# Splitting the gate step of a chunked linear-attention stage into an early key half and a late query half, with the weight products spread evenly

**Profile.** One profiled execution on the slowest core, in us unless ns is written; L12 is line 12 of the kernel. 1 busy time (PEld: TensorE's weight loads), 2 busy tenths in 40 slices (PEclk: granted clock), 3 DMA queues, 4 the chain that ended last, 5 costly groups with the idle time before them and its releaser, 6 DMA issues. The chain is left out here.

```text
span 2380.9 us, 39569 instructions
## 1 busy us (share of the span) xinstructions
PE 2270.3 (95%) x12602; PEld 2076.6 (87%) x12602; DVE 1700.0 (71%) x2516; ACT 1002.8 (42%) x1957; POOL 1205.3 (51%) x1251
## 2 busy tenths in 40 slices
PE   7998999999999988999999999999999988999997
PEld 6988788988879876899999998899999987999996
DVE  6467756366563665888989888766766777878886
ACT  4544363333534444444444446333333335444443
POOL 2653643214333263878787775444444454554552
PEclk9998999999999999999999999999999999999999
DMA  3543536534457565544444456544444447555553
GB/s 123 194 153 111 189 142 215 179 111 164 146 195 226 159 225 205 202 169 161 164 150 164 170 214 243 176 155 154 145 141 154 154 164 248 189 198 196 184 193 108
DMA packets 264595, 412.73 MB, mean 173 GB/s; under 512 B 14108, under 2 KB 186993, under 8 KB 264497
## 3 DMA queue, kind: packets, MB, share of 16 engines
q1 hardware_dynamic: 264497, 411.45, 51.0%
HBM read 313.24 MB, written 98.16 MB: 173 GB/s over the span
## 5 line engine op out<-in xcount | busy, mean ns | idle before, releaser
L1610 PE MATMUL ps<-xo,wq 128*128 128x384 f32 (+1 forms) x1848 | 600.2, 325 | 23.6 <-POOL wq L996 5.2
L1611 PE MATMUL ps<-xo,wq 128*128 128x384 f32 (+1 forms) x1848 | 599.1, 324 | 0.0
L1612 PE MATMUL ps<-xo,wq 128*128 128x384 f32 (+1 forms) x1848 | 598.9, 324 | 0.0
L2458 DVE TENSOR_TENSOR resid<-resid,ps 128x512 f32<-128x512 f32 (+1 forms) x728 | 477.5, 681 | 73.7 <-PE ps L1612 44.9
L996 POOL TENSOR_TENSOR wq<-wu_raw,wq 128x256 fp32r<-128x256 f32 x396 | 378.2, 977 | 106.9 <-ACT wq L1108 106.9
L1610 PEld LDWEIGHTS ps<-xo,wq 128*128 128x128 f32 x1848 | 350.5, 190 | 46.3 <-issue 18.7
L1611 PEld LDWEIGHTS ps<-xo,wq 128*128 128x128 f32 x1848 | 351.1, 190 | 20.1
L1612 PEld LDWEIGHTS ps<-xo,wq 128*128 128x128 f32 x1848 | 351.4, 190 | 0.0
L2475 DVE SCALAR_TENSOR_TENSOR up_y<-up_u,params,up_y 128x768 f32<-128x768 f32 (+1 forms) x264 | 288.3, 1092 | 51.3 <-ACT up_y L1152 31.6
L516 POOL TENSOR_TENSOR wq<-wu_raw,wq 128x256 fp32r<-128x256 f32 x174 | 145.4, 858 | 307.6 <-ACT wq L1229 307.6
L1610 PE MATMUL ps<-wd_hi,hid_hi 128*128 128x512 f32 x704 | 276.0, 392 | 10.3 <-DVE resid L2458 10.3
(11 more groups left out here) (246 smaller groups left out, 4248.2 us busy)
## 6 DMA issues: line engine op xcount, KB each, us to landing
wq<-w_ops SPq DMA_DIRECT2D x176, 512.0 KB, 4.4
wu_raw<-in_w_up_dram SPq DMA_DIRECT2D x89, 512.0 KB, 4.0
w_ops<-wq SPq DMA_DIRECT2D x88, 512.0 KB, 2.6
wq<-m_ops SPq DMA_DIRECT2D x80, 512.0 KB, 3.8
wd_raw<-in_w_down_dram SPq DMA_DIRECT2D x66, 512.0 KB, 5.3
wu_raw<-in_w_in_dram SPq DMA_DIRECT2D x40, 512.0 KB, 4.8
m_ops<-wq SPq DMA_DIRECT2D x40, 512.0 KB, 3.2
x_in<-in_x_prompt_dram SPq DMA_DIRECT2D x32, 512.0 KB, 5.0
```

The lines of the kernel that those rows point to most:

```text
L1610: pe.matmul(out, lh, rh, start=(first and n == 0), stop=False, skip_group_check=skip)
L1611: pe.matmul(out, ll, rh, start=False, stop=False, skip_group_check=skip)
L1612: last = pe.matmul(out, lh, rl, start=False, stop=end, skip_group_check=skip)
L2458: last = dve.tensor_tensor(resid[0:m, t, s], resid[0:m, t, s], ps[0:m, bank, :], ALU.add)
```

**Old kernel.**

| | before |
|---|---|
| time, median of 3 runs | 2382.63 us (2378.74 to 2384.35) |
| the profiled execution: time / span | 2382.63 us / 2380.9 us |
| PE (TensorE matmul) busy | 2270.3 us (95%) |
| DVE (VectorE) busy | 1700.0 us (71%) |
| ACT (ScalarE) busy | 1002.8 us (42%) |
| POOL (GpSimd) busy | 1205.3 us (51%) |

**Computes.**

```python
logg = log_sigmoid(gr @ w_alpha + b_alpha) / 16
b = cumsum(logg, axis=3)                  # inside a chunk
b_last = b[:, :, :, -1:, :]
qt = q * exp(b)
kt = k * exp(-b)
kd = k * exp(b_last - b)
att = where(mask, einsum('nbhik,nbhjk->nbhij', qt, kt), 0)
o_intra = einsum('nbhij,nbhjv->nbhiv', att, v)
ds = einsum('nbhck,nbhcv->nbhkv', kd, v)
decay = exp(b_last[:, :, :, 0, :])
# over the chunks:  s_start = s;  s = decay * s + ds
o = o_intra + einsum('nbhik,nbhkv->nbhiv', qt, s_start)
o = rmsnorm(o, g_gla); y_gla = o * silu(r)
```

**Change tried.** A fourth step, U, stands between X and Y of each full tile that has a next one. It takes the next tile's gate sums, which leave step Y. The exponentials that follow (`gate_exps` on ScalarE) are cut in two: in U only the copy of the sums to `b_cum` and the keys' exponential; in Y, behind the state update, the queries' two exponentials and the decay, now read from the copy in SBUF instead of PSUM (`query_exps`). VectorE's `decays` is cut the same way into `key_decays` (U) and `query_decays` (Y). The 31 products are dealt out evenly over the steps instead of 5:7:4. Waits are added for the buffers that are now written earlier.

```diff
--- before.py
+++ after.py
@@ -64,8 +64,6 @@
 AT_GATE, AT_SUMS, AT_SCORES = (0, 6), (1, 5), (4, 2)
 
 LEFT = 6
-
-STEP_SHARE = {"X": 5, "Y": 7, "Z": 4}
 
 SCORES_TO_OUTPUTS = 2
 
@@ -401,7 +399,7 @@
                 "p_done": NP * NPAIR, "r1_read": NPAIR, "r2_read": NPAIR, "r3_read": NPAIR,
                 "c11_read": NPAIR, "c12_read": NPAIR, "c21_read": NPAIR, "c22_read": NPAIR,
                 "u_done": 2, "y_first": CJ, "conv_step": 2 * CJ, "y_done": 2, "pre": nt, "pre_b": nt,
-                "soft": 3 * nt, "lg": nt, "cum": nt, "cum_read": nt, "dist": nt, "k_end_exp": nt, "qk_exp": nt,
+                "soft": 3 * nt, "lg": nt, "cum": nt, "cum_read": nt, "dist": nt, "k_end_exp": nt, "q_exped": nt, "qk_exp": nt,
                 "att_done": nt, "att_read": nt, "turned": nt, "turned_read": nt, "d1": nt, "d2": full,
                 "state0": nt, "state1": full, "o_squared": nt, "o_mean": nt, "o_rs": 2 * nt, "gla_step": nt,
                 "gla_y": nt, "y_hi": nch * HEADS + CJ, "y_lo": nch * (HEADS - 2) + CJ, "y_lo_first": 2 * nch,
@@ -554,7 +552,9 @@
         def mix_events(b):
 
             products = [(p, i) for p in range(NPAIR) for i in range(NP)]
-            steps = [(s, t) for t in range(TILES[b]) for s in ("XYZ" if tile_cols(b, t)[1] == P else "XZ")]
+
+            steps = [(s, t) for t in range(TILES[b]) for s in ("XUYZ" if tile_cols(b, t)[1] == P else "XZ")
+                     if s != "U" or t + 1 < TILES[b]]
             out, g = [], products.index(AT_SCORES) + 1 + SCORES_TO_OUTPUTS
             for p, i in products[:g]:
                 out.append(("G", p, i))
@@ -563,7 +563,7 @@
             rest = len(products) - g - LEFT
             for n, step in enumerate(steps):
                 out.append(step)
-                upto = len(products) - LEFT - rest + sum(STEP_SHARE[s] for s, _ in steps[:n + 1]) * rest // sum(STEP_SHARE[s] for s, _ in steps)
+                upto = len(products) - LEFT - rest + (n + 1) * rest // len(steps)
                 out += [("G",) + product for product in products[g:upto]]
                 g = upto
             return out + [("G",) + product for product in products[g:]]
@@ -1282,15 +1282,21 @@
                     m = tile_cols(b, t)[1]
                     b_ps = ps[:, B_GATE, 0:2 * P].rearrange("p (q c) -> p q c", q=2)
                     mix.wait(act, "cum", t + 1)
+
+                    mix.wait(act, "q_exped", t)
                     mix.wait(act, "dist", t)
+                    mix.wait(act, "att_done", t)
                     act.activation(b_cum[:, :, 0:m], b_ps[:, :, 0:m], ACT.Copy)
-
-                    act.activation(q_exp[0:HK, :, 0, 0:m], b_ps[0:HK, :, 0:m], ACT.Exp, scale=1 / TAU)
-                    act.activation(q_exp[HK:P, :, 1, 0:m], b_ps[HK:P, :, 0:m], ACT.Exp, scale=1 / TAU)
+                    mix.inc(act.activation(k_exp[:, :, 0:m], b_ps[:, :, 0:m], ACT.Exp, scale=-1 / TAU), "cum_read")
+
+                def query_exps(t):
+                    m = tile_cols(b, t)[1]
+                    mix.wait(act, "cum_read", t + 1)
                     mix.wait(act, "state0", t)
                     mix.wait(act, "state1", min(t, BTS[b] // P))
-                    act.activation(decay[:, :, 0:m // CHUNK], b_ps[:, :, CHUNK - 1:m:CHUNK], ACT.Exp, scale=1 / TAU)
-                    mix.inc(act.activation(k_exp[:, :, 0:m], b_ps[:, :, 0:m], ACT.Exp, scale=-1 / TAU), "cum_read")
+                    act.activation(q_exp[0:HK, :, 0, 0:m], b_cum[0:HK, :, 0:m], ACT.Exp, scale=1 / TAU)
+                    act.activation(decay[:, :, 0:m // CHUNK], b_cum[:, :, CHUNK - 1:m:CHUNK], ACT.Exp, scale=1 / TAU)
+                    mix.inc(act.activation(q_exp[HK:P, :, 1, 0:m], b_cum[HK:P, :, 0:m], ACT.Exp, scale=1 / TAU), "q_exped")
 
                 def k_end_exp(t):
                     m = tile_cols(b, t)[1]
@@ -1390,6 +1396,7 @@
                         continue
                     if ev[0] == "S":
                         gate_exps(0)
+                        query_exps(0)
                     if ev[0] == "C":
                         turned_copy(0)
                     t = ev[1]
@@ -1399,11 +1406,14 @@
                             log_gate(t + 1)
                         if tile_cols(b, t)[1] == CHUNK:
                             o_square(t)
+                    if ev[0] == "U":
+                        gate_exps(t + 1)
                     if ev[0] == "Y":
+                        if more:
+                            k_end_exp(t + 1)
                         o_square(t)
-                    if ev[0] == ("Y" if tile_cols(b, t)[1] == P else "X") and more:
-                        gate_exps(t + 1)
-                        k_end_exp(t + 1)
+                        if more:
+                            query_exps(t + 1)
                     if ev[0] == "Z":
                         o_rs(t)
                         if more:
@@ -1739,6 +1749,7 @@
 
                 def scores(t):
                     m = tile_cols(b, t)[1]
+                    mix.wait(pe, "cum_read", t + 1)
                     mix.wait(pe, "qk_exp", t + 1)
                     mix.wait(pe, "att_read", t)
                     for h in range(HEADS):
@@ -1809,10 +1820,10 @@
                         outputs_1(t)
                         if more:
                             gate_product(t + 1)
+                    if ev[0] == "U":
+                        gate_sums(t + 1)
                     if ev[0] == "Y":
                         outputs_2(t)
-                        if more:
-                            gate_sums(t + 1)
                     if ev[0] == "Z":
                         mean_squares(t)
                         if more:
@@ -2160,22 +2171,28 @@
 
                     mix.inc(dve.scalar_tensor_tensor(lg[0:m, :], lg[0:m, :], 0.0, soft[0:m, :], ALU.min, ALU.subtract), "lg")
 
-                def decays(t):
+                def key_decays(t):
                     c0, m = tile_cols(b, t)
                     ch = m // CHUNK
                     mix.wait(dve, "cum_read", t + 1)
+                    mix.wait(dve, "turned", t)
                     bv = b_cum[:, :, 0:m].rearrange("p q (c i) -> p q c i", c=ch)
                     for q in range(2):
                         last = dve.tensor_tensor(k_end[:, q, 0:m].rearrange("p (c i) -> p c i", c=ch), bv[:, q],
                                                  bv[:, q, :, CHUNK - 1:CHUNK].to_broadcast([P, ch, CHUNK]), ALU.subtract)
                     mix.inc(last, "dist")
+                    dve.tensor_tensor(k_exp[:, :, 0:m], k_exp[:, :, 0:m], qk[:, 2:4, c0:c0 + m], ALU.mult)
+
+                def query_decays(t):
+                    c0, m = tile_cols(b, t)
+                    mix.wait(dve, "k_end_exp", t + 1)
+                    dve.tensor_tensor(k_end[:, :, 0:m], k_end[:, :, 0:m], qk[:, 2:4, c0:c0 + m], ALU.mult)
+                    mix.wait(dve, "q_exped", t + 1)
                     for e in range(2):
                         r = slice(e * HK, (e + 1) * HK)
-                        dve.scalar_tensor_tensor(q_exp[r, :, e, 0:m], q_exp[r, :, e, 0:m], HK ** -0.5, qk[r, 0:2, c0:c0 + m],
-                                                 ALU.mult, ALU.mult)
-                    dve.tensor_tensor(k_exp[:, :, 0:m], k_exp[:, :, 0:m], qk[:, 2:4, c0:c0 + m], ALU.mult)
-                    mix.wait(dve, "k_end_exp", t + 1)
-                    mix.inc(dve.tensor_tensor(k_end[:, :, 0:m], k_end[:, :, 0:m], qk[:, 2:4, c0:c0 + m], ALU.mult), "qk_exp")
+                        last = dve.scalar_tensor_tensor(q_exp[r, :, e, 0:m], q_exp[r, :, e, 0:m], HK ** -0.5, qk[r, 0:2, c0:c0 + m],
+                                                        ALU.mult, ALU.mult)
+                    mix.inc(last, "qk_exp")
 
                 def masked_scores(t):
                     m = tile_cols(b, t)[1]
@@ -2310,7 +2327,8 @@
                     if (p, i) == (3, 6):
                         mix.wait(dve, "c11_read", 4)
                         mix.wait(dve, "c12_read", 4)
-                        decays(0)
+                        key_decays(0)
+                        query_decays(0)
 
                 for ev in mix_events(b):
                     if ev[0] == "G":
@@ -2329,10 +2347,12 @@
                         if more:
                             pre_gate(t + 1)
                             log_gate(t + 1)
+                    if ev[0] == "U":
+                        key_decays(t + 1)
                     if ev[0] == "Y":
                         next_state(t, 1)
                         if more:
-                            decays(t + 1)
+                            query_decays(t + 1)
                     if ev[0] == "Z":
                         if more:
                             masked_scores(t + 1)
```

**Estimate beforehand.** TensorE was taken to set the end, with GLA steps adding waits where products do not cover other engines. Scores +7 less 1.2, gate sums +4 and step X -4 us summed to +6 us: 2389 us, range 2377 to 2398.

**Outcome.** The kernel now needs 0.61% more time.

| | before | after |
|---|---|---|
| time, median | 2382.7 us (2378.74 to 2384.35) | 2396.84 us (2394.77 to 2398.27) |
| ratio, 95% interval | | 1.0061 [1.0044, 1.0079] |
| span of the profiled execution | 2380.9 us | 2397.3 us |

The change makes the kernel slower by 0.61%, about 14 us. The top of the page after: span, then busy time of each engine.

The account below looks back on a forecast made before the run.

Parts of the forecast that it names:

- Scores: 0.9 us in 8 tiles, +7 us, less the 1.2 us of before.: Wait ahead of the scores: about 0.9 us idle in 8 tiles, +7 us, less 1.2 us that goes.
- the 8 tiles of the forecast: About 8 of 14 tiles with a successor get one product between Y and the scores, where 2 or 3 stood.
- the chain itself (3.6 us): Query side between Y and the scores: state update, exponentials, VectorE work, with handovers some 3.6 us.
- the cover at 2.7 us: Between Y and the scores, one product and the mean of squares were to cover about 2.7 us.
- Gate sums: about +4 us.: Wait ahead of the gate sums: single product, second-half outputs lost as cover; 3.1 us should grow by about 4 us.
- Step X: about -4 us.: Wait ahead of X: two products for one late tile in two blocks, state's wait gone; about -4 of 13.1 us.
- Faster if VectorE reaches mask and output sooner, and the scores hardly wait.: VectorE does less between Y and Z; most of the 13.1 us ahead of X goes, about 2373 us; faster 0.23.

**Why the prediction was right in direction, and too small.**

**What was measured.** 2382.7 us before and 2396.84 us after, 14.1 us more (ratio 1.0061, interval 1.0044 to 1.0079). The forecast was slower, 2389 us, range 2377 to 2398: the side and the range held, but the forecast rise of 6 us is less than half of the measured one.

**The main cause.** The time rose because the change adds two costs to a chain that runs through TensorE, ScalarE and VectorE in a fixed order. Each was measured by itself.

1. The even spread leaves too little behind the two steps that need most. With the even spread put into the kernel before, and nothing else, the time rose by 7.6 us, and the scores waited 21.1 us where they had waited 1.2 (profiled in the longest of its ten runs, 2399.49 us). With the change as made, but without the second cost, the time was 8.9 us above before. In most tiles of the first two blocks one product of 2.1 us stands behind X and one behind Y; from the state update to the finished log gate VectorE and ScalarE need 3.7 us, and from the start of the state update to the scores' last operand 3.4 us (173.59 to 176.98 in one tile). The products that U got stand ahead of the second-half outputs, which had waited 1.1 us in all.
2. The split puts the query exponentials behind the state update. In the new `query_exps` all three exponentials wait for `state0` and `state1`, the state updates of the tile's two chunks; before, the query exponentials ran beside the update, ahead of that wait. With the split kept and the products dealt 5:7:4 as before, the kernel took 8.4 us more than before. With the query exponentials allowed to start when the second-half outputs had read their buffer, and nothing else altered, it took 2384.23 us, level with before (0.9996, interval 0.9986 to 1.0006). In the changed kernel the same edit brought 14.1 us above before down to 8.9 (2396.84 and 2392.24 us).

**Step by step.**

- "Scores: 0.9 us in 8 tiles, +7 us, less the 1.2 us of before." The mechanism was right, the term was mis-sized: 13.3 us in 9 waits, +12.1. They are the 8 tiles of the forecast and one with two products. The estimate counted the chain itself (3.6 us) and left out what stands ahead of it in the queues. (It also put the cover at 2.7 us, where 2.1 for a product and 1.02 for the mean of squares give 3.1; that made its wait longer, not shorter.) In one tile VectorE is still busy with weight sums and product outputs for 2.3 us after the second-half outputs have ended, and the scores wait 1.85 us.
- "Gate sums: about +4 us." Right in kind, too small: 3.1 us became 11.2, +8.1. The forecast set no length of the chain against the cover. One product and no second-half outputs ahead of them leave about 0.8 us of waiting in most of the nine tiles that wait. The longest, 3.51 us, comes where VectorE is late by four weight sums, the first of them held up 1.82 us by a DMA; before, with VectorE just as late, the same tile waited 1.05 and 1.55 us.
- "Step X: about -4 us." Right in sign, too small: 13.1 us became 3.0. The reason was only partly the one given, a second product in one tile of two blocks. In just those two tiles, where step X had waited 5.39 and 3.03 us, the scores now wait 3.74 and 3.23 us and X no longer: most of the wait moved. As I read it, VectorE works off its backlog while the scores wait, so the gated output is ready sooner: in every run in which the scores waited 10 us or more in all, step X waited 3.5 us or less.
- Not in the sum: the clock. Over the three stretches in which the GLA runs, PE idles 7.8 us more and is busy 4.5 us more with the same matmuls. After a wait of 3.51 us in front of the gate sums the granted clock was 0.50, and one product took 4.0 us instead of 2.1. These two make the 12.3 us by which the stretches grew.
- "Faster if VectorE reaches mask and output sooner, and the scores hardly wait." The first half happened, step X gained 10 us; the second did not.

That the time stayed within the range is partly luck: the waits that grow were put about 10 us too low and the gain at step X about 6 us too low, so the two errors partly cancel.

**What the runs ruled out.** That more cover for one step alone would heal it: with Y moved directly behind U, two to four products stood between Y and the scores, their wait fell to 2.0 us, and the time stayed at 2396.88 us, as step X waited 9.6 us again and plain products 3.6 us for VectorE. With U moved directly in front of Y the gate sums' wait fell to 1.1 us and the time rose to 2413.71 us, because the key half then stood ahead of the state update and of the squares, and the mean of squares waited 9.9 us. That TensorE's own order is the cost: gate sums ahead of the second-half outputs, alone, gave 1.7 us.

**What stays open.** At the old spread, freeing the query exponentials was worth about 9 us in time, but only 2.4 us of it shows in the three stretches of the two profiles. The rest lies in code that no run altered, and single profiles can't tell whether it follows from the change or is scatter; outside the stretches all profiles together spread over 7.6 us. Counted in the three stretches alone, the split at the old spread costs 3.0 us (359.3 against 356.2) and the even spread without the split 9.3 (365.5), so how the 14.1 us divide between the two stays open. The two kernels with the split at the old spread were timed on different chips, each against the kernel before on the same chip. In the changed kernel the gain is about 5 us, but the two intervals still overlap (1.0023 to 1.0053 and 1.0044 to 1.0079).

**What to carry to other kernels.**

Work that is dealt out to cover latency belongs behind the steps whose answer takes longest; price each step by its chain plus what already stands in the queues of the engines it needs. When a step is cut in two to start one half earlier, look at each wait of the late half: a single wait for one of three operations (here the decay) that is put in front of all three can make a pair of engines that ran side by side take turns. And a wait that disappears ahead of one step may only have moved ahead of an earlier one: add up all waits of the bounding engine, and its busy time, before calling it a gain.

**What the runs showed of the hardware.**

A wait can cost more than its length. Behind 3.51 us of an idle TensorE the granted clock was 0.50, that is 1.2 of 2.4 GHz, for the next 4.87 us; ahead of it, it was 1.00. In the kernel before, the same tile had two waits, of 1.05 and 1.55 us, with matmuls between them, and the clock stayed at 1.00 for the next 4.72 us. A wait of 2.16 us in the third block was followed by a stretch at 0.57:

```profile
802.47:806.40 3.93, 3.93 (x20) 3.81 (x20) 1.78 (x3) 0.00 (x0) 0.00 (x0) 0.57 0.22 85
```

The Trainium skill, page "TensorE: Matmul & The Clock Gate", section "What's actually happening", says that the low rate is the default state and that activity releases it, with two levels, 1.2 and 2.4 GHz; the 0.50 and 1.00 around the wait of 3.51 us agree.
